# Order of the three partial products in a projection block: by kind over eight contraction tiles, in place of alternating in each tile

### Which function is being tuned?

```python
def window_gqa_sink(h, w_qkv, w_out, sink):
    qkv = h @ w_qkv
    ...
def dilated_mixture_attention(h, w_qkv, w_out):
    qkv = (h @ w_qkv).reshape(b, s, N_GROUPS_B, 3, H_B, HEAD_DIM)
    ...
def swiglu(h, w_gate, w_up, w_down):
    return (jax.nn.silu(h @ w_gate) * (h @ w_up)) @ w_down
...
for i in range(DEPTH):
    h = rmsnorm(x, norm_mix[i])
    x = x + (window_gqa_sink if i % 2 == 0 else dilated_mixture_attention)(h, ...)
    h = rmsnorm(x, norm_ffn[i])
    x = x + swiglu(h, w_gate[i], w_up[i], w_down[i])
```

### Which lines change?

In feat_chunk the loop over the tiles is split into three: all tiles of high weight by high activation, then all of low weight by high activation, then all of high weight by low activation. The waits on h_lo stay in the first loop. For a call with one tile the three passes stay next to each other, and their second and third change places.

```diff
         for k in ks:
             if lows is not None:
                 self.T.wait_ge(self.h_low.h, lows + k + 1)
-            ins = self.mm3(out, wh[:, k, :], wl[:, k, :], h[0][:, k, :], h[1][:, k, :], k == 0, k == KT - 1)
+            self.T.matmul(out, wh[:, k, :], h[0][:, k, :], start=k == 0, stop=False)
+        for k in ks:
+            self.T.matmul(out, wl[:, k, :], h[0][:, k, :], start=False, stop=False)
+        for k in ks:
+            ins = self.T.matmul(out, wh[:, k, :], h[1][:, k, :], start=False, stop=k == KT - 1)
         return ins
```

### Where does the old version spend its time?

The page is one execution under the profiler, slowest core; times in us unless marked ns, Lnnn a source line. Parts: engine busy times, 40 slices in busy tenths (PEclk is TensorE's granted clock), DMA queues, the critical chain, the costliest instruction groups (busy, mean ns, idle before and its releaser), DMA issues.

```text
span 2179.4 us, 30673 instructions
## 1 busy us (share of the span) xinstructions
PE 2151.0 (99%) x12586; PEld 1749.3 (80%) x12586; DVE 1005.7 (46%) x1764; ACT 800.3 (37%) x1371; POOL 738.6 (34%) x339
## 2 busy tenths in 40 slices
PE   9999999999999999999999999999999999999999
PEld 8778888888888888888878888887886667877677
DVE  5665555541222333334465555445305673552672
ACT  6544333333333333334443333333215432344531
POOL 3116444455443333333174444442221001332102
PEclk9999999999999999999999999999999999999999
DMA  4103444432322222221134444322111001322002
GB/s 152 40 30 117 143 141 142 144 125 97 109 92 86 81 80 84 78 88 66 32 126 145 145 145 145 135 90 102 59 59 44 1 1 40 106 74 91 1 2 78
DMA packets 57659, 191.53 MB, mean 88 GB/s; under 512 B 8112, under 2 KB 11440, under 8 KB 57264
## 3 DMA queue, kind: packets, MB, share of 16 engines
q1 hardware_dynamic: 46128, 155.82, 21.6%
q10 hardware_dynamic: 11392, 33.75, 4.2%
HBM read 185.35 MB, written 2.10 MB: 86 GB/s over the span
## 4 chain that ended last, share of the span: by engine, by line
PE 88%; DVE 3%; ACT 1%; issue 1%; DVEq 1%; POOL 0%; DMA 0%; POOLq 0%
PE ps L173 21%; PE ps L175 21%; PE ps L174 21%; PE ps L2718 4%; PE ps L176 3%; PE ps L178 3%; PE ps L177 3%; PE ps L2750 2%; PE ps L2730 2%; PE ps L1096 2%; PE ps L1130 1%; PE ps L1112 1%; PE ps L2239 0%; PE ps L2086 0%; PE ps L1152 0%
## 5 line engine op out<-in xcount | busy, mean ns | idle before, releaser
L246 POOL TENSOR_TENSOR w_lo<-w_raw,w_hi 128x1024 fp32r<-128x1024 f32 x282 | 685.3, 2431 | 1336.1 <-ACT w_hi L163 1335.8
L163 ACT ACTIVATE w_hi<-w_raw 128x1024 fp32r<-128x1024 f32 x284 | 300.6, 1059 | 554.8 <-DMA w_raw<-in_wstream 554.4
L173 PE MATMUL ps<-h_hi,w_hi 128*128 128x512 f32 x1168 | 468.3, 401 | 2.5 <-DVE w_lo L288 1.6
L175 PE MATMUL ps<-h_hi,w_lo 128*128 128x512 f32 x1168 | 458.4, 392 | 0.0
L174 PE MATMUL ps<-h_lo,w_hi 128*128 128x512 f32 x1168 | 454.7, 389 | 0.0
L175 PEld LDWEIGHTS ps<-h_hi,w_lo 128*128 128x128 f32 x1168 | 219.3, 188 | 50.2
L173 PEld LDWEIGHTS ps<-h_hi,w_hi 128*128 128x128 f32 x1168 | 219.5, 188 | 49.6 <-issue 1.8
L174 PEld LDWEIGHTS ps<-h_lo,w_hi 128*128 128x128 f32 x1168 | 219.5, 188 | 46.3 <-issue 0.7
L176 PE MATMUL ps<-w_hi,h_hi 128*128 128x256 f32 x416 | 116.0, 279 | 0.0
L178 PE MATMUL ps<-w_hi,h_lo 128*128 128x256 f32 x416 | 114.9, 276 | 0.0
L177 PE MATMUL ps<-w_lo,h_hi 128*128 128x256 f32 x416 | 114.9, 276 | 0.0
(11 more groups left out here) (362 smaller groups left out, 4028.0 us busy)
## 6 DMA issues: line engine op xcount, KB each, us to landing
w_raw<-in_wstream SPq DMA_DIRECT2D x283, 512.0 KB, 3.3
f0mod_rows<-in_wmod ACTq DMA_DIRECT2D x24, 512.0 KB, 4.5
f1mod_rows<-in_wmod ACTq DMA_DIRECT2D x24, 512.0 KB, 4.3
dvS<-dvE SPq DMA_DIRECT2D x64, 32.0 KB, 2.6
out<-x SPq DMA_DIRECT2D x8, 256.0 KB, 3.3
x<-in_x SPq DMA_DIRECT2D x3, 512.0 KB, 6.5
l_dft<-in_dft ACTq DMA_DIRECT2D x4, 384.0 KB, 3.6
l_wuq<-in_wuq ACTq DMA_DIRECT2D x2, 768.0 KB, 6.2
```

The source lines that it names most:

```text
L163: self.A.activation(self.w_hi[:, n % RING, :], self.w_raw[:, n % RING, :], ACT.Copy).then_inc(self.w_high, 1)
L173: T.matmul(out, wh, ah, start=start, stop=False)
L175: return T.matmul(out, wl, ah, start=False, stop=stop)
L246: G.tensor_tensor(c.w_lo[:, n % RING, :], c.w_raw[:, n % RING, :], c.w_hi[:, n % RING, :].bitcast(F32), ALU.subtract).then_inc(c.w_low, 1)
```

### How long did it take before?

| what | value |
|---|---|
| time, median of 3 (range) | 2182.76 us (2180.62 to 2183.89) |
| profiled execution: time, span | 2180.69 us, 2179.4 us |
| PE busy | 2151.0 us (99%) |
| PE weight loads (PEld) busy | 1749.3 us (80%) |
| DVE, ACT, POOL busy | 1005.7, 800.3, 738.6 us |
| share of the chain that ended last: PE | 88% |
| granted TensorE clock, mean | 0.999 |
| L173 w_hi by h_hi, 128x512, x1168 | 468.3 us, mean 401 ns, idle before 2.5 us |
| L174 w_hi by h_lo, 128x512, x1168 | 454.7 us, mean 389 ns, idle before 0.0 us |
| L175 w_lo by h_hi, 128x512, x1168 | 458.4 us, mean 392 ns, idle before 0.0 us |
| weight loads of L173, L174, L175, x1168 each | mean 188 ns each |
| seven tiles (21 matmuls) of a block, first start to first start | 1116.23 to 1121.04 us |

### What was predicted before the run?

The prediction took TensorE, busy 99% of the span, to bound the kernel. It added 2.25 + 3.85 + 0.4 = 6.5 us to 2182.76 us, giving 2189 us, 8 times in 10 between 2184.5 and 2194.

### Faster or slower?

The edit hardly moved the run time (+0.35%).

| | before | after |
|---|---|---|
| median of 6 runs (range), us | 2180.33 (2178.5 to 2183.89) | 2188.93 (2188.6 to 2191.3) |
| span of the profiled execution, us | 2179.4 | 2188.1 |
| granted TensorE clock, mean | 0.999 | 0.998 |
| idle ahead of the first matmul kind of feat_chunk (L173, now L190), us | 2.5 | 6.4 |

The change made the kernel slower: the ratio is 1.0035, 95% interval 1.0025 to 1.0045, 8.6 us by the medians. The time lies where it was forecast (2189 us), but from a lower start: the forecast added 6.5 us to 2182.76, and the kernel before had 2180.33 beside the kernel after.

The account below looks back on a forecast made before the run.

Parts of the forecast that it names:

- The order by kind costs and saves nothing by itself.: All feat_chunk matmuls: every kind loads a tile in 188 ns, no matmul or load is removed; nothing counted for lost repetition.
- The rival that runs of one kind gain the 3 ns by which mean durations differ: Over 3312 matmuls, starts 3 ns closer return 10 us, time about 2179 us; a faster kernel was given 0.07.
- After the three projections the wait is 0.83, 1.71 and 1.31 us, with 0.4 us for restarting.: Blocks after the three output projections: TensorE waits for VectorE's last h_lo, 3.85 us, and some 0.4 us more for restarting.
- At the start 2.25 us are lost.: First block: eighth h_lo tile finished at 12.46 us, 17 matmuls follow, next block near 16.4 in place of 14.15 us.
- Nothing behind takes the delay up.: Behind the four blocks: TensorE has almost no idle time to absorb the delay; the weight stream follows its releases.
- The sum, 6.5 us.: Whole kernel: 2.25 at the start, 3.85 after projections and 0.4 for restarting make it 6.5 us slower, 0.3%.
- The time, 2189 us.: Whole kernel: predicted time 2189 us, 8 times in 10 between 2184.5 and 2194; slower was given 0.66.

### Why was the prediction right, and where its sum was short?

The kernel became 0.35% slower (0.25 to 0.45%), 8.6 us by the medians. **The main cause: the waits for h_lo, the low half of the activations, stayed in the first of the three loops, so in four blocks TensorE asks for the eighth tile of h_lo after seven matmuls in place of 21, and VectorE has not written it.** With only these four of 138 blocks ordered by kind the kernel took 2189.53 us beside 2181.94, a ratio of 1.0032 (1.0021 to 1.0043); with these four left alternating and all others ordered by kind it took 2181.95, a ratio of 1.0000 (0.9991 to 1.0009).

- *The order by kind costs and saves nothing by itself.* Right. The prediction argued from the even starts, 0.229 us apart whichever kind came next; in the kernel after, eight matmuls of one kind take 1.83 to 1.84 us, 0.229 to 0.230 each. The rival that runs of one kind gain the 3 ns by which mean durations differ is refuted by the ratio of 1.0000. The 3 ns was also a partial reading: it separates two of the kinds (389 and 392 ns), and the first has 401. Mean durations of overlapping records were no measure of cost.
- *After the three projections the wait is 0.83, 1.71 and 1.31 us, with 0.4 us for restarting.* Right, 4.25 us forecast. From its first matmul to the first matmul behind it, each of these blocks grew, by 1.00, 1.88 and 1.41 us, 4.29 together; the idle time that the trace puts to the wait is 0.72, 1.58 and 1.14 us. The 0.4 us stood on no row. In the kernel after, the eighth matmul starts about 0.05 us after the last h_lo (203.29 and 203.35) and holds the next one up by 0.34 us instead of 0.23, some 0.16 us for each block or 0.5 in all.
- *At the start 2.25 us are lost.* The term that was mis-sized: the first block grew by 3.37 us (5.61 to 8.98). The wait was as forecast, but the prediction priced the 16 matmuls of passes two and three at the 0.229 us of full clock. From 9.30 us on TensorE had started one matmul every 0.66 us, and the granted clock was 0.50 from about 11.4 to 14.8 us. The last h_lo was there for the matmul at 12.62 us; the 2.2 us at half clock from there on are 1.1 us of work, an estimate from these figures. Passes two and three took 4.41 us. With filler matmuls in the gaps, in one execution, the clock stayed at 1.00 and they took 3.68 us, 0.73 less. The pause ahead of the block was shorter there too, 0.73 us beside 1.66, but the kernel before paused 1.60 us and kept 1.00. Another 0.25 us lies at the end of the first pass, whose last matmul, after its wait, held up the next one by 0.59 us (12.62 to 13.21), where it was 0.34 at full clock (203.35 to 203.69). The size is that of one execution: with only the four blocks by kind the clock stayed at 0.50 for 6.8 us, and the first block grew by 4.37 us.
- *Nothing behind takes the delay up.* Right in the main: from the end of the first block to the end of the next projection 183.30 us became 183.24. One wait, for w_lo late in the dilated attention's projection, was 0.53 us shorter; it was 0.49 shorter too with the four blocks left alternating, where no h_lo was waited for.
- *The sum, 6.5 us.* Short by about the clock's 1.1 us: the four blocks grew by 7.66 us in the profiled executions, of 8.70 in all. What is left, 1.08 us in the projection after the dilated attention, is a fall of the clock to 0.50 that also came in the kernel with the four blocks left alternating, and so is not shown to be the change's. The repeated runs do not resolve this: the interval of the loss is 5.5 to 9.8 us, and holds 6.5 as well as 7.6. Executions with the same mean granted clock leave most of the clock's part out: with only the four blocks by kind they are 6.8 us slower than before (at 0.998, medians 2189.65 and 2182.82; at 0.999, 2187.47 and 2180.68). That clock is listed to 0.001, which is 2 us of the time, so this is rough.
- *The time, 2189 us.* That it was met to within 0.1 us is luck: the sum was 2.1 us short of the difference of the medians, and the 2182.76 us it was added to lay 2.4 us above the median of the six runs before, 2180.33.

The counter-test shows the mechanism from the other side: with everything ordered by kind, but the first pass waiting for h_hi and only the third for h_lo, the kernel took 2182.22 us, a ratio of 1.0005 (0.9997 to 1.0014). The four blocks then lose 2.38 us in place of 7.66, because sixteen matmuls lie between the first need of h_hi and the first need of h_lo. What remains is in part the wait for h_hi, 0.7 us after the projections. The medians show less than 2.38 us because the clock fell less in those executions: at the same mean granted clock they are 2.1 us (at 0.999) and 2.4 us (at 1.000) slower than before.

### To carry to other kernels

When a loop over tiles is split into passes, move each wait to the pass that reads what it guards: here the low half was waited for two passes early, and that alone made a neutral reordering 0.35% slower. The order still matters where the input is late: with the wait moved the four blocks lost 2.38 us, and left alternating they lost nothing. Look at the few blocks that start while their input is still being made, since 4 of 138 carried the whole effect. Price work behind a row of short waits at half clock as well as at full clock, and look at the granted clock in small stretches.

### What did the runs show of the hardware that was not expected?

- The clock falls without a long pause. In the kernel after, TensorE paused 1.66 us ahead of the first block. Then, with single matmuls 0.66 us apart from 9.30 us on, behind gaps of 0.16 us by the matmul rows and 0.36 to 0.48 us by the weight-load rows, the granted clock went from 1.00 to 0.50 at about 11.4 us, and came back at about 14.8 us while the matmuls ran close together. It did so too with only the four blocks by kind, after a pause of 2.66 us; it stayed at 1.00 there in the four other kernels, whose first block had no such row of gaps. The Trainium skill, page "TensorE: Matmul & The Clock Gate", section "What's actually happening", has the same two levels and says that "the default state is throttled, and activity releases the throttle"; the trace agrees in the levels, 0.50 and 1.00, and in the rise behind matmuls that ran close together; which state is the default no run here shows.
- The same wait does not always bring the clock down. Ahead of one block late in the kernel TensorE idles for 2.17 us in both executions, up to 1499.09 us before and up to 1507.83 us after. The five microseconds behind it, first before, then after:

```profile
1499.00:1504.00 5.00, 4.91 (x15) 3.90 (x16) 3.25 (x5) 0.72 (x1) 0.00 (x0) 0.66 0.42 97
```

```profile
1508.00:1513.00 5.00, 5.00 (x22) 4.04 (x22) 2.98 (x5) 0.72 (x1) 0.00 (x0) 1.00 0.49 147
```

Fifteen matmuls at a mean clock of 0.66 stand beside 22 at 1.00. A mean granted clock below 1.000 goes with the spread of 2178.4 to 2186.6 us among 23 executions of the kernel before: by the mean granted clock listed with each, the medians are 2179.4 us at 1.000 (2 executions), 2180.7 at 0.999 (9), 2182.8 at 0.998 (9), 2185.0 at 0.997 (2) and 2186.6 at 0.996 (1). What decides where the clock falls in an execution is open.
